# A hybrid backbone layer on eight cores: nine weight slots, a reordered weight stream, moved final-norm steps, and the recurrence's last scan and both mixer norms in halves of 512 columns

### Which function is being tuned?

```python
def mixer(h, h0_fwd, h0_bwd, p):
    z = h @ p["w_in"]
    xr, yr, u, v = jnp.split(z, [LRU_WIDTH, 2 * LRU_WIDTH, 2 * LRU_WIDTH + SGU_WIDTH], axis=-1)
    xc = dw_conv(xr, p["lru_conv_w"], p["lru_conv_b"], LRU_CONV_LEFT)
    hf = rglru_direction(xc, h0_fwd, ..., False)
    hb = rglru_direction(xc, h0_bwd, ..., True)
    o_lru = jax.nn.gelu(yr) * (hf + hb)
    ...
    o_sgu = u * s.reshape(bsz, n, SGU_WIDTH)
    o = jnp.concatenate([rms_norm(o_lru, p["g_lru"]), rms_norm(o_sgu, p["g_sgu"])], axis=-1)
    return o @ p["w_out"], hf[:, -1], hb[:, 0]

def layer(x, mod, h0_fwd, h0_bwd, p, grid):
    sh1, sc1, g1, sh2, sc2, g2 = jnp.split(mod, N_MOD, axis=-1)
    h = rms_norm(x, p["norm1"]) * (1 + sc1) + sh1
    o, hf, hb = mixer(h, h0_fwd, h0_bwd, p)
    x = x + g1 * o
    h = rms_norm(x, p["norm2"]) * (1 + sc2) + sh2
    x = x + g2 * conv_ffn(h, p, grid)
    return x, hf, hb
```

### What was edited?

The ring gets 9 and later 15 slots; the memory for them comes from the descriptor memory of GpSimd's DMAs, set to 4096 bytes. The output projection's weights go before the modulation weights 16 to 19, and that batch's matmuls, bias and `w2` go between the two token halves of the output projection. The context's input is loaded later. The last scan, its gating, the last sums, the roots and both norms run in halves of 512 tokens, half 1 first. The scaling of the latent result by `fnorm` goes from the context's up-projection to right behind its squares, and there the SiLU of step j is issued after the first tap of step j+1.

```diff
-NSLOT, NSLOT2 = 6, 12
+NSLOT, NSLOT2 = 9, 15
+SCRATCH = 4096
...
-    nc = bass.Bass("TRN2", target_bir_lowering=False)
+    nc = bass.Bass("TRN2", target_bir_lowering=False, dynamic_dma_scratch_size=SCRATCH)
...
-        sp.wait_ge(*p_norm.at(("s", 3)))
+        sp.wait_ge(*p_out.at((1, 7)))
         sp.dma_start(out=flat(x_p), in_=xp_d).then_inc(*x_in["p"].up("x", 16))
...
-    wseq += [wada_d[u] for u in range(16, 20)] + [wout_d[m] for m in range(4)]
+    wseq += [wout_d[m] for m in range(4)] + [wada_d[u] for u in range(16, 20)]
...
-    n_few = next(i for i, w in enumerate(wseq) if w is wdn0) + 5
+    n_few = next(i for i, w in enumerate(wseq) if w is wdn0) + NSLOT - 1
...
-        def use(n, ahead=5):
+        def use(n, ahead=NSLOT - 1):
...
TensorE:
-        mods(3)
         sgu(2)
         sgu(3)
         sums_s()
-        for c in range(4):
+        for c in range(3):
             sums_l(c)
...
+        def last_sums_l(t):
+
+            pe.wait_ge(*a_sq.at(("l", 3, t)))
+            pe.matmul(ps[:, 6 + t, :], lhsT=ones_bf[:], rhs=sql[:, 3, cols(t)], start=False, stop=True).then_inc(
+                *p_norm.up(("l", 3, t)))
...
+        last_sums_l(1)
         for k in (4, 5, 6, 7, 0, 1, 2, 3):
             for m in range(6):
                 out(1, m, [k])
+            if k == 7:
+                last_sums_l(0)
         for t, m in [(1, 6), (1, 7)] + [(0, m) for m in range(8)]:
             out(t, m, range(4, 8))
             out(t, m, range(4))
+            if (t, m) == (1, 7):
+                bank(MODB, (v_mod, (3, 1)))
+                for u in range(16, 20):
+                    mod(u, MODB)
             if (t, m) == (0, 1):
                 sums_n2(1, 6)
...
ScalarE:
+        sq_s(2)
+        sq_s(3)
+        rstd("s", ("s", 3), wide(4), 512.0)
         act.wait_ge(*v_lru.at((3, 2, "ix")))
         for c in range(3):
             sq_l(c)
-        sq_s(2)
-        sq_s(3)
-        rstd("s", ("s", 3), wide(4), 512.0)
-        sq_l(3)
-        rstd(("l",), ("l", 3), wide(6), 512.0)
+        for t in (1, 0):
+            last_sq_l(t)
+            rstd(("l", t), ("l", 3, t), ps[:, 6 + t, :], 512.0)
...
             act.activation(out=sqf[:, m % 3, :], in_=xres[:, m, :], func=AF.Square).then_inc(*a_sq.up(("f", m)))
+            act.activation(out=xres[:, m, :], in_=xres[:, m, :], func=AF.Copy, scale=pp[:, pcols("fnorm", m)]).then_inc(
+                *a_fin.up(m))
...
-            act.wait_ge(*v_tap.at(("p", j, 0, 1)))
-            act.activation(out=ft_p[:, o, 0, :], in_=ft_p[:, o, 0, :], func=AF.Silu).then_inc(*a_silu.up(("p", j)))
-            if j in FINAL:
-                k = FINAL.index(j)
-                act.activation(out=xres[:, k, :], in_=xres[:, k, :], func=AF.Copy, scale=pp[:, pcols("fnorm", k)]).then_inc(
-                    *a_fin.up(k))
+                if h == 0 and j:
+                    psilu(j - 1)
...
VectorE:
+        def last_scan(t):
+
+            s = unit(3, 2)
+            if t == 1:
+                dve.wait_ge(*v_st.at(3))
+                dve.wait_ge(*a_sqrt.at((3, 2)))
+                dve.wait_ge(*v_lru.at((3, 2, "ix")))
+                init = st[:, 3:4]
+            else:
+                init = s[:, 1, T:T + 1]
+            dve.tensor_tensor(out=s[:, 2, cols(t)], in0=s[:, 1, cols(t)], in1=s[:, 2, cols(t)], op=ALU.mult).then_inc(
+                *v_b.up((3, 2, t)))
+            dve.wait_ge(*v_b.at((3, 2, t)))
+            dve.tensor_tensor_scan(out=s[:, 1, cols(t)][:, ::-1], data0=s[:, 0, cols(t)][:, ::-1], data1=s[:, 2, cols(t)][:, ::-1],
+                                   initial=init, op0=ALU.mult, op1=ALU.add).then_inc(*v_lru.up((3, 2, "h", t)))
...
-        for c in range(4):
+        for c in range(3):
             for u in range(3):
                 scan(c, u)
-                if c == 3 and u < 2:
-                    sgu(u + 2)
...
-                mod(3, MODG)
-        scale(w2, 32, "norm2")
-        normed()
-        dve.wait_ge(*a_rstd.at(("l",)))
-        for m in range(4):
-            dve.scalar_tensor_tensor(out=ool[:, m, :], in0=ol[:, m, :], scalar=pp[:, pcols("glru", m)], in1=wide(6),
-                                     op0=ALU.mult, op1=ALU.mult).then_inc(*v_oo.up(("l", m)))
-
+        scan(3, 0)
+        sgu(2)
+        sgu(3)
+        scan(3, 1)
+        last_scan(1)
+        last_gated(1)
+        last_scan(0)
+        last_gated(0)
+        normed_s(1)
+        normed_l(1)
+        normed_s(0)
...
-        for m in range(8):
+        res(1, 0)
+        res(1, 1)
+        normed_l(0)
+        for m in range(2, 8):
             res(1, m)
+        mod(3, MODB)
+        dve.wait_ge(*v_mod.at((3, 1)))
+        scale(w2, 32, "norm2")
         for m in range(4):
             res(0, m)
```

More of the change, by code:

```diff
@@ L13 @@
 T = 512
-NSLOT = 6
 EPS = 1e-6
@@ L371, in pool_program @@
         pool.dma_start(out=wsT[:].rearrange("p a b -> p (a b)"), in_=ws_d).then_inc(*sgu_in.up("ws", 16))
-        load(5)
+        load(NSLOT - 1)
         use(3)
@@ L375, in pool_program @@
             use(1)
-        use(2, 5)
+        use(2)
         for u in range(2):
             use(1)
-        use(2, 4)
-        for u in range(6):
+        use(2)
+        for u in range(2):
             use(1)
-        use(4, 4)
-        use(2, 4)
+        use(4)
+        for u in range(4):
+            use(1)
+        use(2)
         for j in range(NUP):
@@ L566, in sums_s @@
         def sums_s():
-            bank2(4, (v_oo, ("s", 3)))
+            bank(5, (v_oo, ("s", 3, 1)))
+            bank(4, (v_oo, ("s", 3, 0)))
             for m in range(4):
@@ L575, in sums_l @@
             if c == 0:
-                bank2(6, (v_oo, ("l", 3)))
+                bank(7, (v_oo, ("l", 3, 1)))
+                bank(6, (v_oo, ("l", 3, 0)))
             pe.wait_ge(*a_sq.at(("l", c)))
             for t in (1, 0):
-                ins = pe.matmul(ps[:, 6 + t, :], lhsT=ones_bf[:], rhs=sql[:, c, cols(t)], start=c == 0, stop=c == 3)
-            ins.then_inc(*p_norm.up(("l", c)))
+                pe.matmul(ps[:, 6 + t, :], lhsT=ones_bf[:], rhs=sql[:, c, cols(t)], start=c == 0, stop=False)
+        def last_sums_l(t):
+            pe.wait_ge(*a_sq.at(("l", 3, t)))
+            pe.matmul(ps[:, 6 + t, :], lhsT=ones_bf[:], rhs=sql[:, 3, cols(t)], start=False, stop=True).then_inc(
+                *p_norm.up(("l", 3, t)))
         def sums_n2(t, b):
@@ L664, in out @@
             for k in ks:
-                if m == 0 and t == 1:
-                    pe.wait_ge(*v_oo.at(("l", k) if k < 4 else ("s", k - 4)))
+                if m == 0:
+                    pe.wait_ge(*v_oo.at(("l", k, t) if k < 4 else ("s", k - 4, t)))
                 src = ool[:, k, cols(t)] if k < 4 else oos[:, k - 4, cols(t)]
@@ L977, in sq_l, with last_sq_l @@
             act.activation(out=sql[:, c, :], in_=ol[:, c, :], func=AF.Square).then_inc(*a_sq.up(("l", c)))
+        def last_sq_l(t):
+            act.wait_ge(*v_ol.at((3, t)))
+            act.activation(out=sql[:, 3, cols(t)], in_=ol[:, 3, cols(t)], func=AF.Square).then_inc(*a_sq.up(("l", 3, t)))
         act.wait_ge(*consts_in.at("cvec"))
@@ L1251, in scalar_program, with psilu @@
         sq_f(7)
+        def psilu(j):
+            act.wait_ge(*v_tap.at(("p", j, 0, 1)))
+            act.activation(out=ft_p[:, j % 3, 0, :], in_=ft_p[:, j % 3, 0, :], func=AF.Silu).then_inc(*a_silu.up(("p", j)))
         for j in range(NUP):
@@ L1262, in scalar_program @@
                                scale=pp[:, pcols("fw", 48 + fc)]).then_inc(*a_tap.up(("p", j, h)))
-            act.wait_ge(*v_tap.at(("p", j, 0, 1)))
-            act.activation(out=ft_p[:, o, 0, :], in_=ft_p[:, o, 0, :], func=AF.Silu).then_inc(*a_silu.up(("p", j)))
-            if j in FINAL:
-                k = FINAL.index(j)
-                act.activation(out=xres[:, k, :], in_=xres[:, k, :], func=AF.Copy, scale=pp[:, pcols("fnorm", k)]).then_inc(
-                    *a_fin.up(k))
+                if h == 0 and j:
+                    psilu(j - 1)
             if j == 1:
                 rstd(("f",), ("f", 7), wide(6), float(D), rsf[:])
+        psilu(NUP - 1)
         act.activation(out=tmpl[:, 0:1], in_=pp[:, pcols("one")], func=AF.Ln).then_inc(*a_set.up("ln"))
@@ L1363, in sgu, with last_gated, normed_s, normed_l @@
             dve.tensor_tensor(out=gu[:, g, :], in0=wide(b), in1=gu[:, g, :], op=ALU.mult).then_inc(*v_os.up(g))
-        def normed():
+        def last_scan(t):
[12 more added lines that the diff above has]
+                                   initial=init, op0=ALU.mult, op1=ALU.add).then_inc(*v_lru.up((3, 2, "h", t)))
+        def last_gated(t):
+            f, b = unit(3, 1)[:, 1, cols(t)], unit(3, 2)[:, 2, cols(t)]
+            dve.wait_ge(*v_lru.at((3, 2, "h", t)))
+            dve.tensor_tensor(out=b, in0=f, in1=unit(3, 2)[:, 1, cols(t)], op=ALU.add).then_inc(*v_hs.up((3, t)))
+            dve.wait_ge(*v_hs.at((3, t)))
+            dve.wait_ge(*a_gelu.at(("y", 3)))
```

(23 more changed lines are left out.)

### What does the profiler show before the change?

One profiled execution on the slowest core, in us unless ns is written; L12 is line 12 of the kernel. 1 busy time (PEld: TensorE's weight loads), 2 busy tenths in 40 slices (PEclk: granted clock), 3 DMA queues, 4 the chain that ended last, 5 costly groups with the idle time before them and its releaser, 6 DMA issues.

```text
span 720.3 us, 9537 instructions; the slowest of 8 cores (716.3 to 720.3 us)
## 1 busy us (share of the span) xinstructions
PE 607.8 (84%) x3100; PEld 275.1 (38%) x3100; DVE 475.3 (66%) x559; ACT 403.9 (56%) x498; POOL 143.1 (20%) x177
## 2 busy tenths in 40 slices
PE   0356786986269989999999999999999999999992
PEld 0122232454113434444444444434644443444441
DVE  1255989799496658968997889755053457789113
ACT  1447689877932578756555446464243476766311
POOL 2001000100100100322232202101011028876202
PEclk9997897998657999999999999999999999999997
DMA  8997813591996534785334545996539466999923
GB/s 182 222 196 203 125 26 58 78 167 20 186 194 206 78 45 83 111 144 93 62 60 73 95 74 149 154 159 108 99 58 154 81 118 96 210 211 155 166 42 116
DMA packets 23335, 87.46 MB, mean 121 GB/s; under 512 B 2805, under 2 KB 3061, under 8 KB 22264
## 3 DMA queue, kind: packets, MB, share of 16 engines
q0 software_dynamic: 18720, 63.58, 54.7%
q1 hardware_dynamic: 4568, 23.27, 10.2%
HBM read 144.11 MB, written 6.30 MB: 209 GB/s over the span
## 4 chain that ended last, share of the span: by engine, by line
PE 52%; DVE 18%; ACT 10%; issue 9%; DMA 9%; DVEq 1%; POOL 0%; ACTq 0%; POOLq 0%
PE psum_all L738 17%; PE psum_all L789 8%; DMA sb_wring<-wada 5%; PE psum_all L889 5%; DVE ft_p L1660 4%; DMA sb_wring<-win 3%; PE psum_all L493 3%; PE psum_all L875 3%; PE psum_all L668 3%; PE psum_all L725 2%; PE psum_all L545 2%; DVE ft_p L1663 2%; PE psum_all L852 2%; PE psum_all L530 2%; DVE ft L1597 1%
## 5 line engine op out<-in xcount | busy, mean ns | idle before, releaser
L738 PE MATMUL psum_all<-h,sb_wring 128*128 128x512 bf16 x768 | 169.8, 379 | 5.0 <-DVE xres L1478 2.1
L738 PEld LDWEIGHTS psum_all<-h,sb_wring 128*128 128x128 bf16 x768 | 74.4, 98 | 97.5 <-issue 10.4
L1194 ACT ACTIVATE ft<-psum_all,sb_pp 128x1024 f32<-128x1024 f32 x48 | 57.4, 1200 | 55.4 <-PE psum_all L738 55.3
L1597 DVE SCALAR_TENSOR_TENSOR ft<-psum_all,sb_pp,ft 128x1008 f32<-128x1008 f32 x48 | 60.7, 1264 | 23.1 <-ACT ft L1194 23.0
L1600 DVE SCALAR_TENSOR_TENSOR ft<-psum_all,sb_pp,ft 128x1008 f32<-128x1008 f32 x48 | 60.9, 1268 | 5.0
L789 PE MATMUL psum_all<-hid,sb_wring 128*128 128x512 bf16 x240 | 53.3, 379 | 0.9 <-DVE hid L1587 0.9
L451 PE MATMUL psum_all<-sb_csil,sb_wring 128*128 128x2 bf16 x384 | 12.2, 164 | 47.8 <-DMA sb_wring<-wada 34.9
L1660 DVE SCALAR_TENSOR_TENSOR ft_p<-psum_all,sb_pp,ft_p 128x510 f32<-128x510 f32 x48 | 35.7, 744 | 16.2 <-ACT ft_p L1261 16.2
L358 POOL DMA_DIRECT2D sb_wring<-wup x36 | 20.0, 555 | 122.7 <-PE psum_all L668 45.7
L875 PE MATMUL psum_all<-h_p,sb_wring 128*128 128x512 bf16 x192 | 42.6, 379 | 1.4 <-DVE ft_p L1663 1.4
L875 PE MATMUL psum_all<-h_p,wring 128*128 128x512 bf16 x192 | 42.2, 379 | 1.2 <-DVE ft_p L1663 1.2
(11 more groups left out here) (192 smaller groups left out, 1059.2 us busy)
## 6 DMA issues: line engine op xcount, KB each, us to landing
sb_wring<-wup POOLq DMA_DIRECT2D x36, 512.0 KB, 7.5
sb_wring<-wada POOLq DMA_DIRECT2D x24, 512.0 KB, 13.4
x<-xs SPq DMA_DIRECT2D x4, 2048.0 KB, 17.1
sb_wring<-wdn POOLq DMA_DIRECT2D x19, 384.0 KB, 12.7
sb_wring<-win POOLq DMA_DIRECT2D x14, 512.0 KB, 14.6
wring<-wup POOLq DMA_DIRECT2D x12, 512.0 KB, 9.3
wring<-wdn POOLq DMA_DIRECT2D x13, 384.0 KB, 13.9
xres<-xs SPq DMA_DIRECT2D x4, 1024.0 KB, 19.5
```

What stands on the lines that cost most here:

```text
L738: ins = pe.matmul(ps[:, b + t, :], lhsT=wcol(s, k, h), rhs=h2[:, k, cols(t)], start=k == 0, stop=k == 7)
L1194: act.activation(out=ft[:, o, h, :], in_=wide(b), func=AF.Identity, bias=pp[:, pcols("fb", fc)], scale=pp[:, pcols("fw", 48 + fc)]).then_i ...
L1597: dve.scalar_tensor_tensor(out=sv[:, :, 1:64], in0=pv[:, :, 0:63], scalar=pp[:, pcols("fw", fc)], in1=sv[:, :, 1:64], op0=ALU.mult, op1=AL ...
```

### What were the times without the change?

| | |
|---|---|
| time, median of 3 runs | 721.35 us (720.76 to 721.36) |
| profiled execution: time / span of its slowest core | 721.86 us / 720.3 us |
| PE busy | 607.8 us (84%) |
| DVE busy | 475.3 us (66%) |
| ACT busy | 403.9 us (56%) |
| POOL busy | 143.1 us (20%) |
| chain that ended last | PE 52%, DVE 18%, ACT 10%, issue 9%, DMA 9% |

### What was predicted before the run?

It put VectorE's 6.76 us idle before the last chunk's recurrence, waiting for TensorE and its late weights, on the path. 721.35 - 6.3 - 0.4 (context part) gave 714.6 us, 8 in 10 between 710.0 and 718.6.

### Did it help?

New time over old: 1.0048, so close to no change.

The changed kernel takes 724.86 us (median of 7 runs, 723.65 to 726.01), the kernel before 721.36 us in the same comparison. The ratio is 1.0048, 95% interval 1.0032 to 1.0064: slower by half a per cent, on the other side of the forecast. A few executions were disturbed (one of the seven of the kernel before took 805.68 us, against 719.98 to 722.78 us for the others); they are in the medians and ranges, but not in the ratios.

What follows compares the result with a forecast made beforehand.

Steps and rivals of the forecast that it cites:

- The idle 6.76 us before the last chunk is removed: Before the last chunk's recurrence: nine slots and the modulation batch moved later remove VectorE's wait for TensorE, -6.76 us.
- Halving lets TensorE start sooner, worth 2.5 us: After the gated product: last scan, gate and norms in halves let TensorE start sooner, an estimated 2.5 us gained.
- The batch of 64 small matmuls costs 2.3 us, and a bank freed late 0.7 us: Fourth modulation batch, no longer hidden: matmuls 2.3 us, bank freed late by VectorE about 0.7 us, together 3.0 us lost.
- The start gains nothing: Kernel start: limited by transfers whose bytes and order stay, so no gain was counted.
- The context part: Context up-projection: eight scalings leaving win 3.6 us; three before the GELU cost about 3.2, a few tenths elsewhere; net -0.4.
- The other side: Weight stages: 4096 bytes hold too few transfers, no prefetch, every stage waits; near 730 us, slower by over 0.2% 0.04.

### Why was the prediction wrong?

The prediction was 714.6 us with a range of 710.0 to 718.6 and a chance of 0.93 for faster. The kernel took 724.86 us and was 0.48% slower. The main cause: halving the norms made TensorE wait for PSUM bank 4. With only the order of TensorE's output tiles altered, so that bank 4 is asked for later, the changed kernel took 711.37 us, 13.5 us less (12.4 us by the ratios to the kernel before).

- **"The idle 6.76 us before the last chunk is removed": right.** VectorE goes from the gating products into the last chunk's scan with no wait. By the medians over the cores, the output projection starts 6.5 us sooner, at 207.94 us instead of 214.45. Nine slots suffice for that: with the batch's loads and its use put back in their old order it started at 207.12 us.
- **"Halving lets TensorE start sooner, worth 2.5 us": the step that failed.** I followed the data from norm to matmul and left out who holds the banks. The root of the gating norm lies in banks 4 and 5, and the output projection sums its fifth and sixth tile there. VectorE does half 1 of both norms before half 0 of the gating norm, so bank 4 is freed at 215.27 us. TensorE, started at 208.17 us, idled 6.22 us after four matmuls. In the kernel before it had waited 1.05 to 1.44 us at the same place. With scan and norms in one piece again the kernel took 715.49 us; with the halves kept and four tiles first, 711.37 us. What halving is worth by itself stays open: in one piece the projection started 1.06 us later on the cores compared, and the rest of those 4.1 us is a wait of 1.91 us for the same bank and half clock (1.2 GHz) behind a later one.
- **The price of half clock was left out.** Before the wait four matmuls of 512 columns took 1.02 us; after it 20 took 6.96 us instead of 4.3, with a granted clock of 0.61 on average over 215 to 222 us, that is mostly 1.2 GHz. The kernel before paid this as well (20 took 7.25 us on its slowest core, and the granted clock was 0.50 to 0.83 there on the eight cores), so beside it only the idle time is new at this place. New are the half clock near 235 us, and near 254 us on all eight cores instead of two. By the medians over the cores, the output projection's first 24 matmuls took 14.08 us instead of 9.34, from there to the up-projection's first matmul it was 31.3 us instead of 27.1, and the up-projection's first 16 took 5.14 us instead of 3.45: these are the 10.7 us lost between the start of the output projection and the down projection. With 28 idle-filling matmuls in the wait, the clock was 1.00 there and the kernel took 721.34 us, some 3 us less although it does more. The Trainium skill's page "TensorE: Matmul & The Clock Gate" (section "HAM oscillation — how this bites in real kernels") describes idle gaps that throttle TensorE and make the next block of work start cold; this trace agrees, with 6.22 us of idle time and 6.96 us for 20 matmuls behind it. It agrees less well elsewhere: behind a wait of 3.99 us in the context part three of the eight cores did 16 matmuls in 3.61 us, at full clock.
- **"The batch of 64 small matmuls costs 2.3 us, and a bank freed late 0.7 us": mis-sized, and one hid the other.** The matmuls took 1.74 us, the late bank 1.50 us, and the eight matmuls behind it ran at half clock, 1.5 us more. With the batch back in its old place the kernel took 725.50 us, no less. The wait for VectorE's residual steps grew to 3.08 us: the batch had filled it.
- **"The start gains nothing": nearly right.** The input projection's first matmul came 0.9 us sooner (median 47.98 us instead of 48.89).
- **The context part, "3.6 us won in and at the end of the up-projection, 3.2 us lost before the GELU": near in its net by luck, wrong in two sizes and one reason.** I had -0.4 us, the stages gave +0.3 us. The up-projection and the stage behind it gave 4.1 and 1.0 us. Ahead of them 5.4 us were lost: the wait for the GELU grew by 3.3 us, as forecast, but half clock came on top, 2.4 us for 16 matmuls on five of the eight cores and somewhat less, a little later, on the other three. And the gain wasn't due to moving the scalings, as I had it. With the eight scalings back in the up-projection that stage still took 83.31 us (87.44 before), and the kernel 720.70 us. The later SiLU is the likely reason, as the idle time that ended was released by VectorE's taps; no run took it back alone.
- **"The other side: too small a descriptor memory": slower, but not for this reason.** Nine weight transfers and a tenth were issued between 1.55 and 7.0 us without a pause, where the kernel before had issued six, and TensorE's waits for modulation weights fell from 34.9 to 20.5 us in all. No run took another size of that memory.

With the two losses repaired together, bank order and scalings, the kernel took 706.77 us, ratio 0.9805. With these two repairs the change is thus good for about 14 us; the two faults cost about 18.

### What carries over to other kernels?

When an operation is split so that a consumer can start sooner, list for each half also what it releases, and check it against the next thing that the consumer asks for: a PSUM bank that held a root or a sum counts as much as the data. Price a wait of TensorE by its length, by what the matmuls behind it lose to half clock, and by the wait that the same delay causes in VectorE's queue: here taking away a wait of 6.2 us gave 12 to 14 us, and filling it with matmuls gave about 3. Before you count half clock as a loss of the change, look whether the kernel before had it at the same place. When several edits go in together, take each out alone: here the gain and the loss of one "moved step" belonged to different lines.

### What did the hardware show that I had not expected?

In the changed kernel the matmuls ran at half clock at three places within 45 us: on core 3 at 215 to 222 us behind the idle 6.22 us, near 235 us behind a wait of 1.50 us, and near 254 us behind one of 2.10 us. The first two go with the long wait. With it filled by 28 matmuls, and the wait of 1.50 to 1.72 us still there, the granted clock was 1.00 from 215 to 240 us on seven of the eight cores.

The third doesn't. The same wait of 2.10 us stands before the up-projection in every kernel. With four tiles first it left the matmuls behind it at full clock on all eight cores (8 in 1.89 us), and in the kernel before on six of eight. But with the long wait filled, seven cores had a mean of 0.92 between 240 and 262 us; and with scan and norms in one piece, where TensorE had waited only 1.91 us in the projection and kept 1.00 from 215 to 240 us, all eight had 0.92 there (8 in 3.05 to 3.44 us). So neither the short wait alone nor the long one ahead of it decides; what does was not settled.
